# Second group of probability turns and value products moved into the next half's score rows

### What does this kernel compute?

```python
s = jnp.einsum('bqhd,bkhd->bhqk', qb, k) * scale
s = s + cqb[..., None] - ck[:, :, None, :]
s = jnp.where(kpos[None, :] <= qpos[:, None], s, NEG_INF)
p = jax.nn.softmax(s, axis=-1)
o = jnp.einsum('bhqk,bkhd->bqhd', p, v)
y = o * jax.nn.silu(z)          # z = h @ w_in[:, D:]
```

### What does the change do?

The second group of a half is no longer run at the half's end. Its steps are marked B and stand between the score rows of the next half: T0 and T1 before score row 2, the rest up to the places behind row 5. Its output is added, and multiplied with the gate, behind row 6's maximum ("B", "O"). The half's own first group comes after row 6. What depends on the order moves along: the gate's evacuations (zf) go from pieces 7, 15, 23 to 21, 22, 23, the split of the values from pieces 4 and 6 to 21 and 23, the store of a pair's output into the next pair's first half. The last half's second group runs alone at the end (BEHIND).

```diff
-STEPS = [("S", 0), ("D", 2), ("N", 0), ("N", 1), ("D", 1), ("S", 1), ("D", 2), ("N", 2), ("D", 1), ("S", 2), ("D", 3),
-         ("S", 3), ("D", 3), ("S", 4), ("D", 4), ("T", 0, 0), ("T", 0, 1), ("S", 5), ("D", 5), ("V", 0, 0), ("T", 0, 2),
-         ("S", 6), ("D", 6), ("V", 0, 1), ("T", 0, 3), ("S", 7), ("D", 6), ("V", 0, 2), ("D", 1), ("V", 0, 3), ("D", 5),
-         ("T", 1, 0), ("T", 1, 1)]
+STEPS = [("S", 0), ("D", 2), ("N", 0), ("N", 1), ("D", 1), ("S", 1), ("D", 1), ("N", 2), ("D", 2), ("B", "T", 0), ("B", "T", 1),
+         ("S", 2), ("D", 2), ("B", "V", 0), ("B", "T", 2), ("D", 1), ("B", "V", 1), ("B", "T", 3),
+         ("S", 3), ("D", 2), ("B", "V", 2), ("B", "T", 4), ("D", 2), ("B", "V", 3), ("B", "T", 5),
+         ("S", 4), ("D", 2), ("B", "V", 4), ("B", "T", 6), ("D", 2), ("B", "V", 5), ("B", "T", 7),
+         ("S", 5), ("D", 2), ("B", "V", 6), ("D", 1), ("B", "V", 7), ("D", 2),
+         ("S", 6), ("B", "O"), ("D", 3), ("T", 0), ("T", 1), ("D", 2), ("S", 7), ("D", 2), ("R",), ("D", 1), ("V", 0), ("T", 2),
+         ("D", 3), ("V", 1), ("T", 3), ("D", 3), ("V", 2), ("D", 3), ("V", 3), ("D", 9)]
+BEHIND = [("B", "T", 0), ("B", "T", 1)]
 for _kb in range(8):
-    STEPS += [("D", 1 if _kb < 7 else 2), ("V", 1, _kb)] + ([("T", 1, _kb + 2)] if _kb < 6 else [])
+    BEHIND += [("B", "V", _kb)] + ([("B", "T", _kb + 2)] if _kb < 6 else [])
+BEHIND += [("B", "O")]
...
+            def behind(prev, step):                                   # VectorE
+                if step[1] == "T":
+                    p_lo(*prev, 1, step[2])
+                elif step[1] == "O":
+                    output(*prev, 1)
...
-            leaves = [{7: (0, 0), 15: (0, 1), 23: (0, 2), 31: (1, 0), 39: (1, 1), 47: (1, 2)},
+            leaves = [{21: (0, 0), 22: (0, 1), 23: (0, 2), 31: (1, 0), 39: (1, 1), 47: (1, 2)},
...
-                if half == 0 and p == 4 and attend:                   # ScalarE, high part of the values
+                if half == 0 and p == 21 and attend:
...
-            with pe.Fori(0, NPAIR - 1) as j:
-                half_pair(j, 0, True)
-                half_pair(j, 1, True)
-            half_pair(NPAIR - 1, 0, False)
-            half_pair(NPAIR - 1, 1, False)
+            half_pair(0, 0, True, None)
+            with pe.Fori(0, NPAIR - 2) as j:
+                half_pair(j, 1, True, (j, 0))
+                half_pair(j + 1, 0, True, (j, 1))
+            half_pair(NPAIR - 2, 1, True, (NPAIR - 2, 0))
+            half_pair(NPAIR - 1, 0, False, (NPAIR - 2, 1))
+            half_pair(NPAIR - 1, 1, False, (NPAIR - 1, 0))
+            for step in BEHIND:
+                behind((NPAIR - 1, 1), step, None)
```

More of the change, by code:

```diff
@@ L402, in load_keys, with store_y, half0 @@
                 sp.dma_start(Kr[:, pg % RING, :], ck[rows, :]).then_inc(sems[f"k_in{pg % RING}"], 16)
-            def half0(j, more):
+            def store_y(j):
+                sp.wait_ge(sems["o_done"], START["o_done"] + 4 * j + 4)
+                sp.sem_inc(sems["sp_step"], 1)
+                sp.dma_start(d["y"][bass.ds(j, 1)].rearrange("a p n -> (a p) n"), yT[:, 0:SEQ]).then_inc(sems["y_out"], 16)
+            def half0(j, more, first=False):
                 if more:
@@ L409, in half0 @@
                     load_b1(j, 1, 1)
+                if not first:
+                    store_y(j - 1)
+                if more:
                     load_b1(j, 2, 1)
@@ L426, in half1 @@
                         sp.dma_start(f(Hlo[:, k, 0:SEQ]), d["y"][k]).then_inc(sems["y_back"], 16)
[L427 to L430, removed]
             load_b1(0, 1)
@@ L443, in _ @@
             store_kv(0, 0)
-            with sp.Fori(0, NPAIR - 1) as j:
-                half0(j, True)
+            half0(0, True, first=True)
+            with sp.Fori(0, NPAIR - 2) as j:
                 half1(j, True)
+                half0(j + 1, True)
+            half1(NPAIR - 2, True)
             half0(NPAIR - 1, False)
@@ L877, in scores, with turn_p @@
                 mm(out[:, qb * P:n], identb[:, :], maskb[:, :], start=False, stop=True).then_inc(sems["score"], 1)
-            def turn_p(j, hh, grp, kb, more):
+            def turn_p(j, hh, grp, kb, banks=None):
                 u = 12 * hh + 4 * grp + kb
@@ L884, in turn_p @@
                     pe.wait_ge(sems["p_norm"], 16 * j + 8 * hh + QG * (grp + 1))
-                if grp == 0 and kb == 0 and (hh == 0 or more):
-                    pe.wait_ge(sems["kv_nat"], 6 * j + 6 + 3 * hh)
+                if banks is not None:
+                    pe.wait_ge(sems["kv_nat"], banks)
                 pe.wait_ge(sems["p_lo"], START["p_lo"] + 24 * j + u - 1)
@@ L905, in pv_step, with behind, half_pair @@
                 last.then_inc(sems["pv"], 1)
-            def half_pair(j, half, more):
+            def behind(prev, step, banks):
+                if step[1] == "T":
+                    turn_p(*prev, 1, step[2], banks if step[2] == 0 else None)
+                elif step[1] == "V":
+                    pv_step(*prev, 1, step[2])
+            def half_pair(j, half, more, prev):
                 p = 0
+                kept = 6 * j + 6 + 3 * half if half == 0 or more else None
                 for step in STEPS:
@@ L912, in half_pair @@
                     if step[0] == "T":
-                        turn_p(j, half, step[1], step[2], more)
+                        turn_p(j, half, 0, step[1], kept if step[1] == 0 and prev is None else None)
                     if step[0] == "V":
-                        pv_step(j, half, step[1], step[2])
+                        pv_step(j, half, 0, step[1])
+                    if step[0] == "B" and prev is not None:
+                        behind(prev, step, kept)
                     if step[0] == "N" and (half == 0 or more):
@@ L1327, in beside, with half_pair @@
                     evacuate(j, half, *leaves[half][p], attend)
-            def half_pair(j, half, more):
+            def behind(prev, step):
+                if step[1] == "T":
+                    p_hi(*prev, 1, step[2])
+                elif step[1:] == ("V", 7):
+                    o_up(*prev, 1)
+            def half_pair(j, half, more, prev):
                 p = 0
@@ L1334, in half_pair @@
                     if step[0] == "T":
-                        p_hi(j, half, step[1], step[2])
-                    if step[0] == "V" and step[2] == (3, 7)[step[1]]:
-                        o_up(j, half, step[1])
+                        p_hi(j, half, 0, step[1])
+                    if step[0] == "V" and step[1] == 3:
+                        o_up(j, half, 0)
+                    if step[0] == "B" and prev is not None:
+                        behind(prev, step)
                     if step[0] == "D":
@@ L1346, in _ @@
                 beside(-1, 1, p, False, True)
[L1347 to L1351, removed]
+            half_pair(0, 0, True, None)
+            with act.Fori(0, NPAIR - 2) as j:
+                half_pair(j, 1, True, (j, 0))
+                half_pair(j + 1, 0, True, (j, 1))
+            half_pair(NPAIR - 2, 1, True, (NPAIR - 2, 0))
+            half_pair(NPAIR - 1, 0, False, (NPAIR - 2, 1))
+            half_pair(NPAIR - 1, 1, False, (NPAIR - 1, 0))
+            for step in BEHIND:
+                behind((NPAIR - 1, 1), step)
             act.drain()
@@ L1703, in beside @@
                     w_lo((N_B1 + i) % 2, N_B1 + 4 * j + 3 + i + 1)
-                if half == 0 and p == 6 and attend:
+                if half == 0 and p == 23 and attend:
                     ve.wait_ge(sems["v_hi"], j + 1)
@@ L1725, in beside, with behind, half_pair @@
                     ve.drain().then_inc(sems["kq_lo"], 1)
-                if half == 0 and attend and p == 25:
+                if half == 0 and attend and p == 28:
                     ve.wait_ge(sems["z_done"], j + 1)
                     ve.tensor_copy(at_pair(zsS, j).rearrange("p a n -> p (a n)"), zf[:, SEQ:])
-            def half_pair(j, half, more):
+            def behind(prev, step):
+                if step[1] == "T":
+                    p_lo(*prev, 1, step[2])
+                elif step[1] == "O":
+                    output(*prev, 1)
+            def half_pair(j, half, more, prev):
                 p = 0
@@ L1740, in half_pair @@
                         keep_part(j + half, 1 - half, step[1])
+                    if step[0] == "R":
+                        row_sum(j, half, 7)
                     if step[0] == "T":
-                        p_lo(j, half, step[1], step[2])
-                    if step[0] == "V" and step[2] == (3, 7)[step[1]]:
-                        output(j, half, step[1])
+                        p_lo(j, half, 0, step[1])
+                    if step[0] == "V" and step[1] == 3:
+                        output(j, half, 0)
+                    if step[0] == "B" and prev is not None:
+                        behind(prev, step)
                     if step[0] == "D":
@@ L1747, in half_pair @@
                             beside(j, half, p, True, more)
```

(11 more changed lines are left out.)

### What does the profiler show before the change?

The page is one execution under the profiler, slowest core; times in us unless marked ns, Lnnn a source line. Parts: engine busy times, 40 slices in busy tenths (PEclk is TensorE's granted clock), DMA queues, the critical chain, the costliest instruction groups (busy, mean ns, idle before and its releaser), DMA issues.

```text
span 1876.8 us, 31182 instructions
## 1 busy us (share of the span) xinstructions
PE 1729.0 (92%) x10970; PEld 1570.6 (84%) x10970; DVE 861.3 (46%) x1344; ACT 672.8 (36%) x1095; POOL 324.1 (17%) x343
## 2 busy tenths in 40 slices
PE   6999999999999958999999999999966999998997
PEld 5999999999989948988888888888844667668997
DVE  4433333334243375565555555555545333323343
ACT  5111111112043233565556565565543222213222
POOL 4111111100000021213222221213111222210110
PEclk8999999999999979999999999999967999996998
DMA  4111111111211023111111010212035797983102
GB/s 144 40 43 46 46 46 46 46 45 42 66 42 43 12 97 95 47 39 54 46 35 58 24 57 24 68 35 58 24 113 197 268 328 292 342 270 81 34 28 95
DMA packets 173147, 165.08 MB, mean 88 GB/s; under 512 B 19756, under 2 KB 149948, under 8 KB 172966
## 3 DMA queue, kind: packets, MB, share of 16 engines
q1 hardware_dynamic: 162342, 129.51, 22.0%
q0 software_dynamic: 10752, 34.89, 5.1%
HBM read 141.08 MB, written 23.29 MB: 88 GB/s over the span
## 4 chain that ended last, share of the span: by engine, by line
PE 74%; DVE 8%; issue 5%; ACT 4%; DMA 3%; DVEq 2%; ACTq 1%; POOL 1%; POOLq 0%; SPq 0%
PE PS L680 13%; PE PS L682 13%; PE PS L681 12%; PE PS L844 5%; PE PS L845 4%; PE PS L846 4%; PE PS L903 3%; PE PS L952 3%; PE PS L891 2%; DMA Vpages<-in_cache_v 2%; PE PS L874 2%; DVE small L1647 2%; DVE pTl L1658 2%; PE PS L973 1%; PE PS L1073 1%
## 5 line engine op out<-in xcount | busy, mean ns | idle before, releaser
L680 PE MATMUL PS<-Hhi,w_hi 128*128 128x364 f32 (+1 forms) x1344 | 446.2, 332 | 33.6 <-DVE Hlo L1481 28.5
L682 PE MATMUL PS<-Hhi,w_lo 128*128 128x364 f32 (+1 forms) x1344 | 444.7, 331 | 0.0
L681 PE MATMUL PS<-Hlo,w_hi 128*128 128x364 f32 (+1 forms) x1344 | 444.5, 331 | 0.0
L680 PEld LDWEIGHTS PS<-Hhi,w_hi 128*128 128x128 f32 x1344 | 256.1, 191 | 37.4 <-issue 23.9
L844 PE MATMUL PS<-Hhi,w_hi 128*128 128x364 f32 (+1 forms) x768 | 274.5, 357 | 0.1
L681 PEld LDWEIGHTS PS<-Hlo,w_hi 128*128 128x128 f32 x1344 | 256.2, 191 | 0.0
L682 PEld LDWEIGHTS PS<-Hhi,w_lo 128*128 128x128 f32 x1344 | 255.9, 190 | 0.0
L846 PE MATMUL PS<-Hhi,w_lo 128*128 128x364 f32 (+1 forms) x768 | 252.4, 329 | 0.0
L845 PE MATMUL PS<-Hlo,w_hi 128*128 128x364 f32 (+1 forms) x768 | 252.3, 329 | 0.0
L547 POOL TENSOR_TENSOR w_raw<-w_raw,GT 128x1024 f32<-128x1024 f32 x65 | 126.2, 1941 | 696.6 <-DMA w_raw<-in_w_kv 385.2
L1108 ACT ACTIVATE w_hi<-w_raw 128x1024 fp32r<-128x1024 f32 (+1 forms) x97 | 105.5, 1089 | 309.4 <-PE PS L682 294.2
(11 more groups left out here) (273 smaller groups left out, 2457.9 us busy)
## 6 DMA issues: line engine op xcount, KB each, us to landing
Kpages<-in_cache_k SPq DMA_DIRECT2D x64, 512.0 KB, 5.3
Vpages<-in_cache_v POOLq DMA_DIRECT2D x60, 512.0 KB, 6.3
w_raw<-in_w_in_a SPq DMA_DIRECT2D x64, 256.0 KB, 3.0
w_raw<-in_w_ple_gate SPq DMA_DIRECT2D x16, 512.0 KB, 3.6
w_raw<-in_w_kv SPq DMA_DIRECT2D x32, 256.0 KB, 3.1
w_raw<-in_w_in_b SPq DMA_DIRECT2D x32, 256.0 KB, 3.1
parked_x<-X SPq DMA_DIRECT2D x8, 544.0 KB, 5.2
X<-parked_x SPq DMA_DIRECT2D x8, 544.0 KB, 8.4
```

What stands on the lines that cost most here:

```text
L680: mm(out, wh, hi[:, k, s:e], start=(k == 0), stop=False)
L681: mm(out, wh, lo[:, k, s:e], start=False, stop=False)
L682: last = mm(out, wl, hi[:, k, s:e], start=False, stop=(k == nk - 1))
```

### What were the times without the change?

| | us |
|---|---|
| median of 3 runs | 1876.99 (1875.25 to 1880.03) |
| profiled execution | 1878.54, its span 1876.8 |
| TensorE busy | 1729.0 (92%) |
| VectorE, ScalarE, GpSimd busy | 861.3, 672.8, 324.1 |
| value products waiting for p_lo, 750 to 1330 us | 26.2 in 29 waits |

### What was expected?

TensorE was taken as the bound where the change acts, busy 46 to 49 of every 50 us. Loop -26 + 13 + 9, some -4 us, and last pair -5 us gave about -9 us: 1868 us, range 1855 to 1880.

### Did it help?

The edit hardly moved the run time (+0.25%).

The changed kernel takes 1882.10 us, median of 13 runs (1878.33 to 1883.67), against 1877.25 us (1873.48 to 1880.03) for the kernel before: ratio 1.0025, 95% interval 1.0017 to 1.0034. It is a quarter of a per cent slower. In the profiled executions the attention's last output is done at 1427.16 us instead of 1422.54.

What follows compares the result with a forecast made beforehand.

Steps and rivals of the forecast that it cites:

- TensorE is the bound, and the change removes nearly all of the 26 us that value products waited: Loop, second group: 29 waits of value products for the second half of their probabilities, 26.2 us, nearly all removed.
- The late output makes the gate's evacuation late and stalls TensorE by 2.2 us in six pairs, 13 us: First halves: gate's first evacuation waits for the previous output; piece 24 needs that bank, stalling about 2.2 us, 13 us total.
- The other new waits are about 1.5 us a pair, 9 us: First group's products, held back by Silu and table load, and by query remainder in the other half: 9 us.
- The loop gains 4 us: Loop total: 26 us of waits removed, 13 and 9 us of new ones added, some 4 us faster.
- The last pair gains 5 us: Last pair: first half's second group, 14 us alone before, goes under the last half's scores; 5 us faster in all.
- The way named to the other side: Late output meets its product's slow form, 2.13 instead of 0.69 us; both halves' stalls 6 us a pair; slower given 0.15.

### Why was the prediction wrong?

The prediction was 1868 us, 9 us faster, with a range up to 1880 us; the kernel became 4.9 us slower, 1882.1 us. The cause is the order of ScalarE's and VectorE's queues around the moved steps. It made new waits of TensorE that are longer than the waits it removed: 6.57 us in a pair instead of 4.58, while the pair's time without waits fell only from 79.89 to 79.30 us. With the output put ahead of the seventh maximum and the second head's query split four to five pieces earlier, the waits fell to 4.97 us a pair and the kernel took 1866.67 us, 0.6% under the kernel before (ratio 0.9937, interval 0.9915 to 0.9958). Nothing else of the change was altered in that run, so moving the second group is not what costs.

Even so, that run gained little in the loop itself: its six pairs behind the first half took 505.67 us instead of 507.30, since the waits, 4.97 us a pair, are still 0.4 us longer than before and the rest of a pair is only 0.6 us shorter. Most of the gain lies at the two ends: the first half, which has no second group to take in, took 33.83 us instead of 40.65, and the last pair, which takes one in, 74.93 instead of 78.34.

- "TensorE is the bound, and the change removes nearly all of the 26 us that value products waited": right in kind. The old waits of 4.58 us a pair are gone from their places.
- "The late output makes the gate's evacuation late and stalls TensorE by 2.2 us in six pairs, 13 us": right, and exact: 2.23 us, 13.4 us in all. Moved ahead of the maximum, the output no longer stalls it, and the kernel took 1875.41 us alone with that (ratio 0.9987 against 1.0025). But not all of the 2.2 us was to be had: 1.44 us a pair came back at two first products. In the first half the exponential, counted from the half's start, came 1.6 us earlier, while TensorE came 2.2 us earlier; in the other half the maximum and the exponential stood behind the output and came 0.9 us later.
- "The other new waits are about 1.5 us a pair, 9 us": this is the term that failed. They measured 4.3 us a pair. The sum had no term for 1.26 of them: with the last products gone from the end of a half, nine dense pieces are left there, and they do not cover output, weight split, query copies and low part, so that the next half's first piece waits for the query's evacuation. With that split earlier alone the kernel took 1876.75 us. The other 3.1 us are products waiting for low parts, where I had counted 1.5; 0.68 us of them is a product of the second group, whose waits I had counted as removed. The largest, 1.60 us, stood behind the first head's query low part on VectorE: four pieces later, the wait was 0.30 us. By an estimate from the rows in the last section, about 1.5 of the 3.1 us come from small VectorE copies that met GpSimd's work: the 0.68 us, and 0.83 of the 1.60.
- "The loop gains 4 us": it lost. The six pairs after the first half took 517.96 us instead of 507.30, 10.7 us more. Waits and work account for 6 x 1.4 = 8.4 us of it. The rest is clock: behind three of the 2.23 us waits the granted clock was low for a short stretch (the last section has the rows), and those three halves took 1.0, 1.0 and 0.8 us longer than the others, while the kernel before has one such stretch, of about 0.6 us.
- "The last pair gains 5 us": about right. It took 0.9 us more than before while it took in a second group, which was worth 6.9 us in the first half of the loop (33.80 instead of 40.65 us): 6.0 us gained.
- The way named to the other side, stalls of 6 us a pair where 3.8 were removed, 1885 us, is nearly what happened: 6.57 where 4.58 were. Its reason was not: the output's product, which took 2.13 us in every first half of the loop before, took 0.68 to 0.69 us wherever it stood.

That waits simply move, whatever one does, is refuted as a rule and true in part. With the first head's query low part later, 1.3 us were saved at one product and 0.9 lost at the next half's first piece, the clock fell in seven places instead of three, and the kernel took 1887.41 us. With this move, the output's and the query split's together it took 1873.84 us: the next half then waited 1.86 us for the weight split, which gave back what the product had saved (5.10 us of waits a pair instead of 4.97), and behind three of these waits the clock fell, at 1.6 us each.

What stays open: the first score row starts 0.9 us later than before (753.78 instead of 752.92), in work that the change does not touch, and 0.7 to 1.9 us later in all five runs. And why the clock falls behind some of the equal waits and not behind others was not tried, nor was the clock changed alone. Why a pair without its waits became 0.6 us shorter is not explained either.

### What carries over to other kernels?

When work of one stage is put inside the next, look at each engine's queue and not only at the bound engine's gaps: an instruction that waits there holds all that stands behind it, whether or not that needs it. List for each moved step what stands ahead of it and behind it on every engine, for both kinds of half and for the end of the stage, from which the work has been taken away. A pair's time less its visible waits was the same to 0.05 us over five changed orders (79.27 to 79.32 us, in the pair that starts near 1000 us, where these five had a full clock), so waits can be summed as prices, but only after asking which queue the saved time then meets.

### What did the runs show of the hardware?

A copy of 64 columns on VectorE took ten times as long while GpSimd was at work. In the kernel before the copy into knT took 176 to 178 ns in all eight cases; in the changed kernel 1.90 us in seven of eight. VectorE's timeline of the changed kernel, and GpSimd's under it:

```profile
1062.92 1.32 DVE L1723 TENSOR_TENSOR KB<-stageK,KA 64x1024 fp32r<-64x1024 f32 x1
1064.16 1.90 DVE L1748 COPY knT<-stageK 128x64 f32 x1
1066.26 0.62 DVE L1695 TENSOR_TENSOR pTl<-PS,pTh 128x256 fp32r<-128x256 f32 x2 [0.20 <-issue]
1080.70 1.02 DVE L1733 COPY qd<-stageQ 64x64 f32 x1
...
1063.14 2.88 POOL L558 TENSOR_TENSOR w_raw<-w_raw,GT 128x1024 f32<-128x1024 f32 x1
1079.64 2.03 POOL L590 TENSOR_SCALAR Pb<-Pb,small 128x1024 f32<-128x1024 f32 x1 [1.54 <-DVE small L1689]
```

The copy into knT ends at 1066.06 and GpSimd's product at 1066.02, so it seems to have waited for all of it; the low part behind it is what TensorE waited 0.68 us for at 1066.74. The product itself took 2.88 us instead of its usual 1.92. The Trainium skill, "SBUF — State Buffer", section "Terms", says that VectorE and GpSimd arbitrate for one port pair that is held for a full instruction, and that the loser is fully blocked. The trace agrees, with these two ends 0.04 us apart. No run here moved one of the two instructions, so the lock itself was not tested. The copy of 64 columns into qd, 0.19 us elsewhere, took 1.02 us ahead of the 1.60 us wait, and it too ends 0.05 us behind a GpSimd instruction. In the kernel before it was the output's product on VectorE that met GpSimd's, in all seven first halves of the loop:

```profile
1034.86 2.13 DVE L1667 TENSOR_TENSOR yT<-yT,zf 64x512 f32<-64x512 f32 x1
...
1034.53 1.92 POOL L547 TENSOR_TENSOR w_raw<-w_raw,GT 128x1024 f32<-128x1024 f32 x1
```

The low part behind it began at 1036.91, and TensorE waited 1.22 us for that at 1037.65. So the new order did not do away with the collision, but let it meet other VectorE instructions, two copies that again stand ahead of low parts.

TensorE's granted clock fell after a single wait of 2.2 us, and not every time. Three of the six zf waits of the changed kernel, those at 857, 1202 and 1289 us, have such a stretch behind them, and that at 944 us has not:

```profile
856.00:860.00 4.00, 2.62 (x13) 2.60 (x14) 1.91 (x2) 3.08 (x6) 0.00 (x0) 0.76 0.53 161
942.00:946.00 4.00, 1.76 (x14) 1.72 (x14) 2.69 (x4) 2.20 (x6) 0.00 (x0) 1.00 0.34 118
1288.00:1292.00 4.00, 3.27 (x14) 3.19 (x15) 1.32 (x2) 3.71 (x7) 0.00 (x0) 0.57 0.71 215
```

The third number from the end is the mean granted clock, here a mix of full speed, 2.4 GHz, and half of it, 1.2 GHz. In each of these stretches TensorE had just stood still for the same 2.2 us. A pair with such a stretch took about 1 us more than one without (86.87 and 86.86 us instead of 85.86). With all three moves made it took 1.6 us more (85.97 us instead of 84.37), behind a wait of 1.86 us. In the two runs with the output moved ahead and the first head's low part left in place, which have no 2.2 us wait, the clock was full in every 4 us from 788 to 1344 us. So time with a low clock came here on top of a wait on TensorE; that the wait is its reason is not shown.
